# Front transfers of a projection stage reordered, and the last modulation product issued earlier

**Trace summary.** The page is one execution under the profiler, slowest core; times in us unless marked ns, Lnnn a source line. Parts: engine busy times, 40 slices in busy tenths (PEclk is TensorE's granted clock), DMA queues, the critical chain, the costliest instruction groups (busy, mean ns, idle before and its releaser), DMA issues. The chain is left out here.

```text
span 791.7 us, 16053 instructions; the slowest of 8 cores (780.5 to 791.7 us)
## 1 busy us (share of the span) xinstructions
PE 713.4 (90%) x6483; PEld 639.7 (81%) x6483; DVE 362.9 (46%) x810; ACT 367.3 (46%) x738; POOL 164.9 (21%) x129
## 2 busy tenths in 40 slices
PE   0488899999999979999999989999989999879798
PEld 0156678799899979998888888998979888758697
DVE  0349468101001144457868532454564655435574
ACT  1336657221111455644545344665665666434550
POOL 0403562211110832332433210000000001000233
PEclk9988999999999999999999999999999999989999
DMA  8964351473224764662433226445455557795871
GB/s 235 279 189 135 93 158 43 133 242 136 62 67 130 232 199 142 202 188 63 142 85 102 79 85 187 131 134 162 140 169 145 153 146 239 215 271 180 256 261 55
DMA packets 102481, 124.00 MB, mean 157 GB/s; under 512 B 27000, under 2 KB 76472, under 8 KB 102152
## 3 DMA queue, kind: packets, MB, share of 16 engines
q1 hardware_dynamic: 101832, 122.84, 51.9%
q10 hardware_dynamic: 576, 0.14, 0.1%
HBM read 98.47 MB, written 24.48 MB: 155 GB/s over the span
## 5 line engine op out<-in xcount | busy, mean ns | idle before, releaser
L1665 PE MATMUL attention_u<-h_hi,w_hi 128*128 128x264 f32 (+3 forms) x416 | 131.5, 316 | 5.0 <-PEq L149 2.7
L1666 PE MATMUL attention_u<-h_lo,w_hi 128*128 128x264 f32 (+3 forms) x416 | 125.3, 301 | 0.0
L1667 PE MATMUL attention_u<-h_hi,w_lo 128*128 128x264 f32 (+3 forms) x416 | 124.9, 300 | 0.0
L1665 PEld LDWEIGHTS attention_u<-h_hi,w_hi 128*128 128x128 f32 x416 | 80.2, 193 | 19.2 <-issue 16.4
L855 PE MATMUL hgrn_u<-h_hi,w_hi 128*128 128x344 f32 (+3 forms) x288 | 95.5, 332 | 0.0
L857 PE MATMUL hgrn_u<-h_hi,w_lo 128*128 128x344 f32 (+3 forms) x288 | 87.4, 304 | 0.3 <-issue 0.3
L856 PE MATMUL hgrn_u<-h_lo,w_hi 128*128 128x344 f32 (+3 forms) x288 | 87.4, 303 | 0.0
L1666 PEld LDWEIGHTS attention_u<-h_lo,w_hi 128*128 128x128 f32 x416 | 80.3, 193 | 0.0
L1667 PEld LDWEIGHTS attention_u<-h_hi,w_lo 128*128 128x128 f32 x416 | 80.0, 192 | 0.0
L420 PE MATMUL project_acc<-h_hi,w_hi 128*128 128x416 f32 (+2 forms) x224 | 74.5, 333 | 0.0
L422 PE MATMUL project_acc<-h_hi,w_lo 128*128 128x416 f32 (+2 forms) x224 | 74.3, 332 | 0.0
(11 more groups left out here) (270 smaller groups left out, 1526.5 us busy)
## 6 DMA issues: line engine op xcount, KB each, us to landing
w_raw<-in_w_qkv SPq DMA_DIRECT2D x36, 512.0 KB, 4.5
project_x<-in_xT SPq DMA_DIRECT2D x8, 1032.0 KB, 9.2
project_before_h<-in_w_ada SPq DMA_DIRECT2D x4, 2048.0 KB, 18.3
w_raw<-in_w_g SPq DMA_DIRECT2D x16, 512.0 KB, 5.8
w_raw<-in_w_b SPq DMA_DIRECT2D x12, 512.0 KB, 4.4
scratch_i_rows<-project_parts SPq DMA_DIRECT2D x16, 256.0 KB, 3.6
project_w_gate<-in_w_ada SPq DMA_DIRECT2D x2, 2048.0 KB, 13.8
hgrn_past_v<-scratch_i_rows SPq DMA_DIRECT2D x16, 256.0 KB, 3.7
```

The lines of the kernel that those rows point to most:

```text
L1665: pe.matmul(to, w_hi[b][:, k, :], h_hi[:, k, c], start=(k == 0), stop=False)
L1666: pe.matmul(to, w_hi[b][:, k, :], h_lo[:, k, c], start=False, stop=False)
L1667: mm = pe.matmul(to, w_lo[b][:, k, :], h_hi[:, k, c], start=False, stop=(k == KD - 1))
```

**Old kernel.**

| | before |
|---|---|
| PE busy | 713.4 us (90%) |
| DVE busy | 362.9 us (46%) |
| ACT busy | 367.3 us (46%) |
| POOL busy | 164.9 us (21%) |
| mean granted TensorE clock, core 2 | 0.973 |
| PE busy in 30 to 40, 50 to 60, 60 to 70, 90 to 100 us | 3.86, 8.32, 8.20, 7.32 us |
| granted clock in the same stretches | 0.81, 1.00, 0.66, 0.83 |

**Computes.**

```python
shift, scale, gate = jnp.split(jax.nn.silu(c) @ w_ada + b_ada, 3, axis=-1)
h = rmsnorm(x, norm_gain) * (1 + scale[:, None]) + shift[:, None]
# u = h @ w_in; the i columns of it ("values") are the first product that is taken
i_h = ib.astype(jnp.float32).reshape(n, t, B_HEADS, B_I_HEAD)
# lower bounds of the forget gate, from hgrn_lb_logits
f = lbh + (1.0 - lbh) * jax.nn.sigmoid(fb.astype(jnp.float32).reshape(n, t, B_HEADS, B_F_HEAD))
```

**Patch.** Parts 2 and 3 of w_ada are loaded ahead of the value weights' second half; the small tables that the modulation does not need (ones_h, the q and k gains, the lower-bound logits, the valid flags) are loaded behind x block 2, under a semaphore apart. On TensorE the product of part 3 is issued before the third early value block and its sums in the middle of it. ScalarE copies it ahead of the value weights' second half, and VectorE makes the second modulation and scales x block 0 ahead of the remainders of those weights. The mean square of block 2 is taken after value block 2 and not 1. The lower bounds are computed after the blocks of h, and the table copies with them.

```diff
--- before.py
+++ after.py
@@ -196,8 +196,10 @@
     rows_of = lambda b: SAMPLE_COLS if b == VALUES - 1 else slice(EACH * (b % 2) + P * (b // 2), EACH * (b % 2) + P * (b // 2) + P)
     count_of = lambda b: P if b < VALUES - 1 else ST
 
-    begun_after = {2 * i - 2 if i == 3 else 2 * i - 3: i for i in range(2, NH)}
+    begun_after = {2 * i - 2 if i < 4 else 2 * i - 3: i for i in range(2, NH)}
     EARLY = 3
+
+    LIMITS_AT = VALUES - 4
     W = 32
     CHUNKS = (2, 0, 3, 1)
     FC = NT // 5 // 4 * 4 + 4
@@ -232,7 +234,8 @@
 
         ones_raw = sb("ones_raw", [P, P])[:, :]
         FIRST_SMALL = ((c_sb[:, :, :], "cT"), (ones_d[:, :], "ones_d"), (t["eps"][:, :], "eps"), (t["ident"][:, :], "ident"))
-        LATER_SMALL = ((b_sb[:, :], "b_ada"), (gain_sb[:, :], "norm_gain"), (ones_raw, "ones_h"), (t["gains"][:, :], "qk_gain"), (lb2[:, :, :], "lb"))
+        MOD_SMALL = ((b_sb[:, :], "b_ada"), (gain_sb[:, :], "norm_gain"))
+        LATER_SMALL = ((ones_raw, "ones_h"), (t["gains"][:, :], "qk_gain"), (lb2[:, :, :], "lb"))
         before_h = [nc.alloc_sbuf_tensor_at(f"project_before_h{i}", [P, KD, NT], F32, offset=t["h_place"] + 4 * KD * NT * i) for i in range(2)]
         w_ada = [before_h[c // 2][:, :, EACH * (c % 2) + HC:][:, :, 0:CH] for c in range(4)]
         v_raw_half = [before_h[i][:, :, HC + CH:HC + CH + CH // 2] for i in range(2)]
@@ -243,7 +246,7 @@
         ada_ps = [ps(f"ada_ps{i}", [P, 24, 2], F32) for i in range(2)]
         gate_ps, ss_ps = ada_ps[1][:, 16:24, :], ps("ss_ps", [P, CH], F32)
 
-        first_small, later_small = sem("first_small_loaded"), sem("later_small_loaded")
+        first_small, mod_small, later_small = sem("first_small_loaded"), sem("mod_small_loaded"), sem("later_small_loaded")
         ada_in = [sem(f"w_ada{c}_loaded") for c in range(4)]
         v_raw_in = [sem(f"v_raw{j}_loaded") for j in range(2)]
         gate_in = [sem(f"w_gate{i}_loaded") for i in range(2)]
@@ -324,16 +327,19 @@
             load_ada(sp, 0)
             load_values(sp, 0)
             load_ada(sp, 1)
-            for dst, src in LATER_SMALL:
-                sp.dma_start(dst, dr[src]).then_inc(later_small, 16)
+            for dst, src in MOD_SMALL:
+                sp.dma_start(dst, dr[src]).then_inc(mod_small, 16)
             load_x(sp, 1)
+            load_ada(sp, 2)
+            load_ada(sp, 3)
+            load_values(sp, 1)
+            load_x(sp, 2)
             for e in range(2):
                 for f in range(2):
                     sp.dma_start(valid_raw[e][P // 2 * f:P // 2 * (f + 1), :], dr["valid"][e::2]).then_inc(valid_in, 16)
-            load_ada(sp, 2)
-            load_values(sp, 1)
-            load_ada(sp, 3)
-            for i in range(2, 5):
+            for dst, src in LATER_SMALL:
+                sp.dma_start(dst, dr[src]).then_inc(later_small, 16)
+            for i in range(3, 5):
                 load_x(sp, i)
             for b in range(VALUES):
                 if b - 1 in begun_after and begun_after[b - 1] + 3 < NH:
@@ -436,9 +442,10 @@
             ada_part(pe, 2)
             values(pe, 1, range(4))
             ada(pe, 2)
-            values(pe, 2, range(4))
             ada_part(pe, 3)
+            values(pe, 2, range(2))
             ada(pe, 3)
+            values(pe, 2, range(2, 4))
             for b in range(VALUES):
                 values(pe, b, range(4, KD) if b < EARLY else range(KD))
                 if b in begun_after:
@@ -526,16 +533,17 @@
             root(act, 1)
             high(act, 1, 0)
             copy_part(act, 2)
+            copy_part(act, 3)
             for k in range(4, KD):
                 values_high(act, k)
-            copy_part(act, 3)
             high(act, 0, 1)
             square(act, 2)
             high(act, 1, 1)
-            act.wait_ge(s["lb_diff_done"], 1)
-            act.activation(lb2[:, :, :], lb2[:, :, :], ACT.Exp).then_inc(s["lb_exp_done"], 1)
             for b in range(VALUES):
                 copy_values(act, b)
+                if b == LIMITS_AT:
+                    act.wait_ge(s["lb_diff_done"], 1)
+                    act.activation(lb2[:, :, :], lb2[:, :, :], ACT.Exp).then_inc(s["lb_exp_done"], 1)
                 if b in (2, 3):
                     square(act, b + 1)
                 if b in begun_after:
@@ -641,26 +649,34 @@
                .then_inc(s["select_set"], 1)
             for k in range(4):
                 values_low(dve, k)
-            dve.wait_ge(later_small, 16 * len(LATER_SMALL))
-            dve.tensor_copy(t["ones_h"][:, :], ones_raw)
+            dve.wait_ge(mod_small, 16 * len(MOD_SMALL))
             modulation(dve, 0)
             scaled(dve, 0, 0)
             low(dve, 0, 0)
             scaled(dve, 1, 0)
             low(dve, 1, 0)
+            modulation(dve, 1)
+            scaled(dve, 0, 1)
             for k in range(4, KD):
                 values_low(dve, k)
-            modulation(dve, 1)
-            for i in range(2):
-                scaled(dve, i, 1)
-                low(dve, i, 1)
-            dve.tensor_scalar(t["gains"][:, 0:1], t["gains"][:, 0:1], -(HD ** -0.5), None, ALU.mult)
+            low(dve, 0, 1)
+            scaled(dve, 1, 1)
+            low(dve, 1, 1)
             dve.wait_ge(valid_in, 16 * 4)
             for e in range(2):
                 for f in range(2):
                     rows = slice(P // 2 * f, P // 2 * (f + 1))
                     dve.tensor_copy(valid[rows, e:VALUES - 1:2], valid_raw[e][rows, f:VALUES - 1:2])
             dve.tensor_copy(valid[:, VALUES - 1:VALUES], valid_raw[0][:, VALUES - 1:VALUES]).then_inc(s["valid_set"], 1)
+
+            for b in range(VALUES):
+                if b in begun_after:
+                    for step in (scaled, low):
+                        for half in range(2):
+                            step(dve, begun_after[b], half)
+            dve.wait_ge(later_small, 16 * len(LATER_SMALL))
+            dve.tensor_copy(t["ones_h"][:, :], ones_raw)
+            dve.tensor_scalar(t["gains"][:, 0:1], t["gains"][:, 0:1], -(HD ** -0.5), None, ALU.mult)
             dve.tensor_tensor(lb_s[:, :], lb2[:, 0, :], lb2[:, 1, :], ALU.max).then_inc(s["steps"], 1)
             dve.wait_ge(s["steps"], 3)
             dve.tensor_tensor(lb2[:, :, :], lb2[:, :, :], lb_s[:, :].unsqueeze(1).broadcast_to([P, 2, BH]), ALU.subtract) \
@@ -674,12 +690,6 @@
             dve.wait_ge(s["lb_diff_done"], 3)
             dve.tensor_scalar(lb1[:, :], lb[:, :], -1.0, 1.0, ALU.mult, ALU.add).then_inc(s["lb_diff_done"], 1)
             dve.wait_ge(s["lb_diff_done"], 4)
-
-            for b in range(VALUES):
-                if b in begun_after:
-                    for step in (scaled, low):
-                        for half in range(2):
-                            step(dve, begun_after[b], half)
             for n, u in TILE_UNITS:
                 leave_tile(dve, n, u)
                 if (n, u) == (3, 0):
```

**Predicted.** The prediction took TensorE's three waits for VectorE's low halves of h in the first 100 us as what the change acts on; +0.4 +3.5 -4 summed to about zero, so no change, 794.5 us, range 790 to 799.

**Effect.** Slower: a run takes 1.6% more time than it did.

The changed kernel takes 814.24 us (median of 6 runs, 805.21 to 839.28) against 793.87 us for the kernel before in the same comparison. Both medians hold runs in which one die ran at a lower clock; without those the ratio is 1.0163, 95% interval 1.0138 to 1.0188, so the change costs about 13 us (0.0163 of 793.87). The forecast was 794.5 us in 790 to 799.

The account below looks back on a forecast made before the run.

Parts of the forecast that it names:

- the reordered transfers cost nothing: At the last modulation product: the transfers reordered there were already in when TensorE came to them, so no loss was counted.
- the sum: The forecast's total over three places in the first 100 us: +0.4 +3.5 -4, about zero, rest of the kernel untouched.
- The wait ahead of the fifth value block: Block of columns 2, later mean square: fifth value block starts at 82 to 84 instead of 79.5, 2.5 to 4.5 us lost.
- a slowed scaling: Ahead of the fifth block: GpSimd's fold starts just before VectorE's scaling; such a meeting stretched four scalings to 5.19 from 1.68 us.
- the strongest way to a slower kernel: Idle before the fifth block of 4 us or more halves TensorE's clock for a block, later wait not going: about 799 us.
- the later wait: ScalarE's 2.90 us store wait at 88.80, which made most of TensorE's 2.68 us at 94.16; forecast to go.
- the vanished store wait ahead of the seventh block: Store of value block 2 no longer behind an x load: ScalarE's wait and slow matmuls go, about 4 us gained.
- The early last product with the value remainders behind the scaling: Sums end 1.9 us earlier, but 2.50 us of remainders precede the first low half: TensorE resumes at about 62.2, 0.4 us later.

**Why the prediction was wrong.**

The main cause of the measured 1.6%, about 13 us, is that three moves of the change make TensorE wait longer for the low parts of h in the first 105 us. The mean square of x block 2 went behind a later value block, where ScalarE's root of it stands behind a copy that waits for a store and behind another square. Four small transfers went from behind x block 1, so that two loads of 2 MB follow at its heels and its last packets land up to 10 us late. And the remainders of the value weights went between the last scaling and the low halves that TensorE needs. Moves put back in the changed kernel, with the time against the kernel before (95% interval) and the start of the seventh value block in the mean of the cores:

| put back | ratio | seventh block, us |
|---|---|---|
| nothing | 1.0163 (1.0138 to 1.0188) | 104.5 |
| transfer order | 1.0107 (1.0064 to 1.0151) | 104.3 |
| place of block 2's mean square | 1.0117 (1.0062 to 1.0172) | 98.7 |
| both | 1.0044 (1.0023 to 1.0065) | 95.7 |
| both, and the order of the value remainders | 0.9982 (0.9961 to 1.0002) | 90.8 |
| (kernel before) | 1 | 93.2 |

By the time alone neither of the first two is clear of the changed kernel; both together are, and the third is clear of that kernel in turn. The parts do not add up: the transfer order is worth 0.2 us at the seventh block by itself and 2.9 us once the mean square is back, since the long wait ahead of the fifth block takes up the earlier start. What the last kernel still has of the change, the early last product on TensorE, the later small tables and the late lower bounds, costs nothing that its time shows.

- That the reordered transfers cost nothing, as they had already landed when TensorE came to them, was the step that failed first, since it looked at the moved parts of w_ada and not at what was in flight ahead of them; the sum had no term for it. With the four small transfers gone from behind it, x block 1 had two 2 MB parts issued on its heels, at 21.91 instead of about 30 us. On core 0 half of its packets landed as before (29.2 and 29.5 us), the last ones at 43.0 instead of 33.1. ScalarE's square of that block waited up to 9.4 us, and as it stands ahead of the high part of block 0, the first value matmul moved from 40.4 to 43.9 us in the mean and to 48.8 on the worst core. With the four transfers of the valid flags alone back behind x block 1 (and the mean square in its old place) no core had a first value matmul after 42.2 us, and the time was 1.0045 instead of 1.0117. The Trainium skill's page "DMA: Bandwidth & Descriptors", section "Why a DMA increments its semaphore by 16 and not by 1", says that a DMA runs on up to 16 engines that finish independently, all of which must be done; a last few per cent that come late are what that would look like. The packet records used here do not tell the engine, so which ones lagged is not shown.
- The wait ahead of the fifth value block was seen, its size was not. The forecast had 2.5 to 4.5 us, for a square ahead of the root and a slowed scaling. From the fourth to the sixth block it was about 9.5 us more (7.4 and 2.1). This is the term of the sum that was furthest off. Two things were not in it. ScalarE's copy of value block 2 waited 5.07 us for the store of value block 0, which had been issued behind two x blocks; and with the idle of 6.87 us the granted clock fell to half, where it stayed for the first 6 us of the next block. The forecast had named such an idle and the half clock as the strongest way to a slower kernel, about 799 us, but had not added them; and its condition, that the later wait stays, did not hold. The scaling was as feared: eight took 6.06 us instead of 3.27, as GpSimd's fold had begun 0.8 us earlier. With the root moved ahead of copy and square, the time from the fourth to the fifth block fell from 13.0 us in the mean to 5.8 on seven cores of eight, which shows that ScalarE's order made the wait; 17.6 instead of 14.0 us from there to the seventh block then took about half of it back. (The start of the fifth block before, which the forecast has as 79.5, is 79.3 in the trace; that changes nothing.)
- The forecast gain from the vanished store wait ahead of the seventh block was about 4 us. The wait went, as forecast, and from the sixth to the seventh block it was 2.8 us less (6.0 against 8.8).
- The early last product with the value remainders behind the scaling was put at 0.4 us lost. The idle was right: 3.64 us, where the forecast's own times give some 3.7 (TensorE resumes at 62.2, six matmuls of 0.23 us after its sums end at 57.1). It missed that the low halves, pushed back, meet GpSimd's fold: with the two other moves put back, four took 5.21 us instead of 1.68 on core 6, and TensorE stopped a second time, for 1.16 us. That kernel was still 0.4% or 3.5 us above the kernel before. With the remainders in their old place as well, the idle was 1.24 us, the clock in 60 to 70 us stayed at 0.98 to 1.00, and that loss went. So the early product does help TensorE, but not with the remainders behind it.
- The sum failed for a further reason: it was made of the rows of one core, core 2. There the late transfer cost nothing: its first value matmul came at 40.3 us, against 40.8 before. On other cores it came up to 8.8 us later than before, and the metric is the slowest of eight.

On the meetings of VectorE and GpSimd, the Trainium skill's page "SBUF — State Buffer", section "SBUF: two separate sides", says that the two share a port pair as an exclusive lock: of a GpSimd instruction and a VectorE instruction with two inputs in SBUF, whichever begins first has it for its whole length, and the other waits. The traces agree where the order is plain. In the changed kernel a fold began 0.78 us ahead of the first scaling, and that scaling took 1.88 us instead of 0.48 and ended 0.3 us behind the fold. With the transfer order and the mean square put back, a low half that began 0.21 us after the fold took 2.60 us. Where the fold begins inside an unbroken run of VectorE, both outcomes stand in the traces, and what decides between them is not shown: in the kernel before, core 0, one fold began 0.21 us into a scaling and the next scaling took 2.59 us; another began 0.22 us into a scaling, the next five instructions took 0.48 us each, and the fold took 4.52 us instead of 2.4.

Left open: what became of gains at the seventh block. The kernel with the root first was 3.0 us ahead of the changed kernel there, and its cores ended at the same time in the mean. The last kernel was 2.4 us ahead of the kernel before there; it took 0.8 us more from there to the last value block and 2.2 us more from that to the end. TensorE's idle behind 150 us was 33.9 us in it against 32.0 in the kernel before, in the mean of the cores. These are single executions, and the cause is not shown.

**What to carry to other kernels.**

Before removing small transfers from between large ones, see which load they hold the next large one away from: they may be what lets a block that others wait for land whole. When one step of an in-order engine is moved, list what stands ahead of it in the new place (a copy that needs a store, a square for a later block), and add the waits of those, not only their durations. Read the wait of every core, not of the slowest of one execution, when the change touches transfers.

**What the runs showed of the hardware that was not expected.**

- Two 2 MB loads issued 0.6 us behind a 1 MB load let its first half land at 29.2 us (29.5 before) and its last packet at 43.0, 10 us later than before (core 0); with 7.7 us of issue between them the last packet came at 32.2 us. Between cores of one execution the wait for it ran from none to 9.4 us.
- Four loads of 64 rows of 68 bytes held the queue's issue for 6.0 to 7.7 us, while the two of 2 MB behind them took 1.63 us together. Issued directly behind x block 1, the same two took 9.44 us.
- When GpSimd's fold and a run of VectorE meet, one of them is slowed: eight scalings took 3.27 or 6.06 us, four low halves 1.68 or 5.21, and one fold of 128 x 1,032 took 2.4 or 4.5 us. A fold that began about 0.2 us into a VectorE instruction had either outcome.
